# Moving the outer products of the state update, and re-ordering the last two iterations, in an eight-core hybrid recurrent decoder

**Profiler page.** The page is one execution under the profiler, slowest core; times in us unless marked ns, Lnnn a source line. Parts: engine busy times, 40 slices in busy tenths (PEclk is TensorE's granted clock), DMA queues, the critical chain, the costliest instruction groups (busy, mean ns, idle before and its releaser), DMA issues.

```text
span 925.8 us, 23899 instructions; the slowest of 8 cores (915.8 to 925.8 us)
## 1 busy us (share of the span) xinstructions
PE 784.1 (85%) x8246; PEld 524.4 (57%) x8246; DVE 589.8 (64%) x1157; ACT 491.1 (53%) x927; POOL 277.5 (30%) x383
## 2 busy tenths in 40 slices
PE   0576598989989898998989898989989898989774
PEld 0454365765747565574757575765847465665531
DVE  5876736647474754668475656747676765666655
ACT  3383655636355555445555565737366555645443
POOL 7301212222213354453212222222214444541320
PEclk9887779999888988797999999999989989798787
DMA  8994363736245345439662562231314344250302
GB/s 186 188 210 106 49 121 92 127 83 131 85 61 149 110 128 124 145 101 203 223 178 70 170 159 68 93 84 47 113 33 121 102 144 117 70 157 17 106 13 101
DMA packets 112804, 106.14 MB, mean 115 GB/s; under 512 B 78400, under 2 KB 87504, under 8 KB 112288
## 3 DMA queue, kind: packets, MB, share of 16 engines
q1 hardware_dynamic: 98944, 67.41, 24.7%
q0 software_dynamic: 11728, 33.28, 19.7%
q10 hardware_dynamic: 2016, 3.93, 1.2%
HBM read 91.82 MB, written 34.02 MB: 136 GB/s over the span
## 4 chain that ended last, share of the span: by engine, by line
PE 59%; DVE 18%; issue 9%; ACT 6%; DMA 3%; POOL 2%; SPq 1%; DVEq 1%; ACTq 0%; POOLq 0%
PE P_bank L380 40%; PE Q_bank L380 17%; DVE xo L1530 3%; DVE wout L782 2%; DVE S L1450 2%; ACT L2045 2%; PE P_bank L432 1%; ACT gu L1254 1%; DVE S L1456 1%; DMA gF<-scr_g 1%; SPq L1135 1%; DMA scr_g<-g 1%; DVE attG L1413 1%; DVE gb L1444 1%; ACT ga L1241 1%
## 5 line engine op out<-in xcount | busy, mean ns | idle before, releaser
L380 PE MATMUL P_bank<-hT,win 128*128 128x256 bf16 x2432 | 296.5, 279 | 15.4 <-DVE xo L1530 13.6
L380 PEld LDWEIGHTS P_bank<-hT,win 128*128 128x128 bf16 x2432 | 235.2, 100 | 58.1 <-issue 19.6
L380 PE MATMUL P_bank<-wout,mixT 128*128 128x512 bf16 x512 | 134.5, 411 | 46.3 <-ACT gu L1254 32.8
L380 PEld LDWEIGHTS P_bank<-wout,mixT 128*128 128x128 bf16 x512 | 49.2, 103 | 115.6 <-issue 74.6
L380 PE MATMUL P_bank<-win,hT 128*128 128x512 bf16 (+1 forms) x512 | 109.1, 368 | 1.0 <-ACT vtok L1353 1.0
L1711 POOL TENSOR_TENSOR rs<-rs,sz 128x512 f32<-128x512 f32 x48 | 61.1, 1272 | 92.6 <-ACT rs L1340 87.1
L1396 DVE TENSOR_TENSOR hT<-P_bank,pp 128x1024 bf16<-128x1024 bf16 x32 | 39.2, 1225 | 71.1 <-PE P_bank L432 71.1
L380 PEld LDWEIGHTS P_bank<-win,hT 128*128 128x128 bf16 x512 | 52.2, 106 | 41.7 <-issue 20.7
L1656 POOL CAST SbH<-S 128x192 bf16<-128x192 f32 x48 | 17.6, 366 | 171.4 <-DVE S L1456 171.4
L1618 DVE SCALAR_TENSOR_TENSOR mixT<-Q_bank,pp,rs 128x256 bf16<-128x256 f32 x96 | 41.8, 476 | 38.0 <-POOL rs L1711 37.9
L1685 POOL TENSOR_TENSOR zz<-zz,ga 128x512 f32<-128x512 f32 x16 | 18.8, 1177 | 128.8 <-DVE ga L1572 128.7
(11 more groups left out here) (300 smaller groups left out, 1551.9 us busy)
## 6 DMA issues: line engine op xcount, KB each, us to landing
xt<-xp SPq DMA_DIRECT2D x16, 512.0 KB, 7.7
xo<-xp SPq DMA_DIRECT2D x16, 512.0 KB, 5.3
y<-xo SPq DMA_DIRECT2D x16, 512.0 KB, 4.7
xt<-y SPq DMA_DIRECT2D x16, 512.0 KB, 3.8
win<-w_in POOLq DMA_DIRECT2D x14, 512.0 KB, 13.1
xo<-y SPq DMA_DIRECT2D x14, 512.0 KB, 4.9
yp<-xo SPq DMA_DIRECT2D x14, 512.0 KB, 2.8
wout<-w_out POOLq DMA_DIRECT2D x8, 512.0 KB, 12.5
```

The source lines that it names most:

```text
L380: return pe.matmul(out, lhsT=lhsT, rhs=rhs, start=start, stop=stop, skip_group_check=True)
```

**Old kernel.**

| | before |
|---|---|
| median of 3 runs, us | 933.74 (928.53 to 958.31) |
| profiled execution, us | 927.08 |
| its span on the slowest core, us | 925.8 |
| PE busy, us (share) | 784.1 (85%) |
| DVE busy | 589.8 (64%) |
| ACT busy | 491.1 (53%) |
| POOL busy | 277.5 (30%) |
| chain that ended last, PE / DVE / issue / ACT | 59% / 18% / 9% / 6% |
| granted clock of the slowest core | 0.894 |

**Task.**

```python
h = rmsnorm(x, norm_g);  p = h @ w_in
qa, fa, ia, za, qb, kb, vb, zb, rb, uc, zc = split(p)
# HGRN2: 6 heads, 64x64 state;  GLA: 6 heads, 32x64 state;  both per chunk:
#   S_new = exp(b_last) * S + (k * exp(b_last - b))^T v
#   o     = (q * exp(b)) S + causal(q k^T decay) v
o_a = head_rmsnorm(recurrence(silu(qa), k(fa), ia)) * silu(za)
o_b = head_rmsnorm(recurrence(qb, kb, vb, decay(rb))) * silu(zb)
# S5: 16 groups, 64 complex states, scan over time
y_c = gelu(s5(uc));  y_c = y_c * sigmoid(y_c @ w_glu + b_glu);  o_c = y_c * silu(zc)
x   = x + concat(o_a, o_b, o_c) @ w_out
# after two layers: y = rmsnorm(x, final_norm_g); all final states are outputs too
```

**Change tried.** Matrix products U stand ahead of both parts of the output product, instead of between them. At the end (a = 15 is the last block): `y` stands behind `attG` and behind units 0 to 5 of block 14's first output half, on TensorE and in the ring; VectorE and ScalarE are re-ordered to match; the samples' output product of layer 1 is in two parts, one on each side of the last `sums` product; the last block's output product takes units 0 to 5 first, in the order in which they come, then 6 and 7, and its fourth part has a bank of ring Q; the final norms of block 14 and of the samples stand elsewhere.

```diff
+        def RO(kind, o):
+            return Q if kind == "out11" and o == NB - 1 else P
...
-            if a == NB - 1:
-                Q.plan("y", a)
             if ina:
                 for j in range(4):
                     Q.plan("aG%d" % j, a)
+            if a == NB - 1:
+                Q.plan("s_sm", 1)
+                Q.plan("y", a)
...
-                P.plan("out11", o)
+                RO("out11", o).plan("out11", o)
...
         def pe_out_last(o):
+            kinds = ("out00", "out01", "out10", "out11")
...
-            kinds = ("out00", "out01", "out10")
+            for j in range(3):
+                pe.wait_ge(*Q.emptied("o%d" % j, o))
+                for kind in kinds:
+                    if j == 0:
+                        pe.wait_ge(*RO(kind, o).before(kind, o))
+                    part(kind, (j, j + 3))
             pe.wait_ge(sm["mix_c"], 2 * (o + 1))
             for kind in kinds:
-                pe.wait_ge(*P.before(kind, o))
-                part(kind, (6, 7))
-            for j in range(2):
-                pe.wait_ge(*Q.emptied("o%d" % j, o))
-                for kind in kinds:
-                    part(kind, (j, j + 3))
-            pe.wait_ge(*Q.emptied("o2", o))
-            for kind in kinds:
-                part(kind, (2, 5)).then_inc(P.full, 1)
-            pe.wait_ge(*P.before("out11", o))
-            part("out11", (6, 7, 0, 3, 1, 4, 2, 5)).then_inc(P.full, 1)
+                part(kind, (6, 7)).then_inc(RO(kind, o).full, 1)
...
ScalarE, in an iteration
-            if it == NB + 1:
-                act_s_fin()
...
+            if o == NB - 2:
+                act_ystat(o)
             if ina:
                 act_sq(a, 0)
                 act_sq(a, 1)
+            if it == NB + 1:
+                act_s_fin()
...
-            if o == NB - 2:
-                act_ystat(o)
...
VectorE, in an iteration
-            if S9 is not None:
-                dve_s_out(S9)
-            if ina:
+            if S9 == 0:
+                dve_s_out(0)
+            if a == NB - 1:
+                dve_s5(a)
+                dve_attH(a, 0)
+                dve_s5scan(a)
+                dve_carry(a)
+                dve_attH(a, 1)
+            elif ina:
...
+            if ina:
+                dve_attG(a)
             if a == NB - 1:
                 dve_gelu(a)
-            if ina:
-                dve_attG(a)
...
-            if it == NB + 1:
-                dve_s_fin()
...
                 dve_out(o, 1, 1)
+            if it == NB + 1:
+                dve_s_fin()
...
+            if o == NB - 2:
+                dve_yfin(o)
             if ina:
                 dve_mix(a, 0)
...
                 dve_mix(a, 1)
+            if S8 == 1:
+                dve_s_out(1)
...
-            if o == NB - 2:
-                dve_yfin(o)
...
TensorE, in an iteration
+            if ina:
+                pe_attG(a)
             if a == NB - 1:
+                pe_s_sm(1)
+                pe_out(o, 0, ((0, 6),))
                 pe_y(a)
-            if ina:
-                pe_attG(a)
...
             if ino:
                 pe_glu(o)
-            if 0 <= o < NB - 1:
-                pe_out(o, 0, ((0, 6),))
             if ina:
                 pe_U(a)
             if o == NB - 1:
                 pe_out_last(o)
+            elif o == NB - 2:
+                pe_out(o, 0, ((6, 8),))
             elif ino:
-                pe_out(o, 0, ((6, 8),))
+                pe_out(o, 0, ((0, 6), (6, 8)))
...
+            if S8 == 1:
+                pe_s_out(1, (0,))
             if ina:
                 pe_sums(a, 2)
+            if S8 == 1:
+                pe_s_out(1, (1,))
```

More of the change, by code:

```diff
@@ L324, in build @@
                 Q.plan("s_hT", at(it, 2))
-            if at(it, 8) is not None:
-                Q.plan("s_sm", at(it, 8))
+            if at(it, 8) == 0:
+                Q.plan("s_sm", 0)
             if ino:
                 P.plan("out10", o)
-                P.plan("out11", o)
+                RO("out11", o).plan("out11", o)
             if inb:
@@ L624, in part @@
                 for u in us:
-                    ins = mm(P.bank(kind, o)[:, :], mixT[:, u, t * 128:(t + 1) * 128], wout[:, u, hf * 512:(hf + 1) * 512], u == 6, u == 5)
-                return ins
-            kinds = ("out00", "out01", "out10")
+                    ins = mm(RO(kind, o).bank(kind, o)[:, :], mixT[:, u, t * 128:(t + 1) * 128], wout[:, u, hf * 512:(hf + 1) * 512],
+                             u == 0, u == 7)
+                return ins
+            for j in range(3):
[4 more added lines that the diff above has]
+                    part(kind, (j, j + 3))
             pe.wait_ge(sm["mix_c"], 2 * (o + 1))
             for kind in kinds:
-                pe.wait_ge(*P.before(kind, o))
-                part(kind, (6, 7))
-            for j in range(2):
-                pe.wait_ge(*Q.emptied("o%d" % j, o))
-                for kind in kinds:
-                    part(kind, (j, j + 3))
-            pe.wait_ge(*Q.emptied("o2", o))
-            for kind in kinds:
-                part(kind, (2, 5)).then_inc(P.full, 1)
-            pe.wait_ge(*P.before("out11", o))
-            part("out11", (6, 7, 0, 3, 1, 4, 2, 5)).then_inc(P.full, 1)
+                part(kind, (6, 7)).then_inc(RO(kind, o).full, 1)
         def pe_s_hT(l):
@@ L725, in pe_s_sm, with pe_s_out @@
             mm(Q.bank("s_sm", l)[:, 0:96], ones, sbm[:, 96:192], True, True).then_inc(Q.full, 1)
-        def pe_s_out(l):
+        def pe_s_out(l, halves):
             pe.wait_ge(sm["a_mx"], 3 * (l + 1))
             pe.wait_ge(sm["a_mc"], 3 * (l + 1))
-            for hf in range(2):
+            for hf in halves:
                 kind = "s_o%d" % hf
@@ L1311, in act_ystat_last @@
             act.wait_ge(sm["mix_c"], 2 * (o + 1))
-            act.wait_ge(*P.emptied("out%d1" % t, o))
+            act.wait_ge(*RO("out%d1" % t, o).emptied("out%d1" % t, o))
             act.wait_ge(sm["y_fin"], 2 * i)
@@ L1528, in dve_out @@
             r = res(o)
-            dve.wait_ge(*P.filled(kind, o))
-            dve.tensor_tensor(out=r[:, t, hs], in0=P.bank(kind, o)[:, :], in1=r[:, t, hs], op=ALU.add).then_inc(P.done(kind, o), 1)
+            R = RO(kind, o)
+            dve.wait_ge(*R.filled(kind, o))
+            dve.tensor_tensor(out=r[:, t, hs], in0=R.bank(kind, o)[:, :], in1=r[:, t, hs], op=ALU.add).then_inc(R.done(kind, o), 1)
         def dve_qk(b):
@@ L2325, in build @@
                 pe_project("qa", b, QA + 1, 2, "qa")
-            if a == NB - 1:
-                pe_y(a)
             if ina:
                 pe_attG(a)
+            if a == NB - 1:
+                pe_s_sm(1)
+                pe_out(o, 0, ((0, 6),))
+                pe_y(a)
             if inb:
@@ L2349, in build @@
                 pe_out_last(o)
+            elif o == NB - 2:
+                pe_out(o, 0, ((6, 8),))
             elif ino:
-                pe_out(o, 0, ((6, 8),))
+                pe_out(o, 0, ((0, 6), (6, 8)))
             if S2 is not None:
                 pe_s_hT(S2)
-            if S8 is not None:
-                pe_s_sm(S8)
+            if S8 == 0:
+                pe_s_sm(0)
             if ino and o < NB - 1:
@@ L2401, in build @@
                     pe_s_o(sl, j)
-            if S8 is not None:
-                pe_s_out(S8)
+            if S8 == 0:
+                pe_s_out(0, (0, 1))
             if inb:
```

**Predicted.** TensorE was taken to bound the pipeline, with short stalls. About 12 us there, counted as 8 after the give-back, plus 9 us at the end made 17 us off 928.5 to 933.7: likeliest 915 us, range 903 to 928.

**Effect.** The edit saved 4.4% of the run time.

The changed kernel takes 889.06 us (median of 4 runs, 886.28 to 891.35) against 931.13 us for the kernel before: a ratio of 0.9557, 95% interval 0.9503 to 0.9611. That is some 41 us, where 17 were forecast, and outside the range of 903 to 928 us. The ratio goes by fast runs and so leaves out the one run of the kernel before that took 958.31 us.

What follows compares the result with a forecast made beforehand.

Steps and rivals of the forecast that it cites:

- U falls into TensorE's wait for the bank of the second column half: Pipeline: U first, its 0.86 us fill TensorE's 2.05 us stall (32.8 us in sum); state update follows 0.8 to 1 us sooner.
- the 0.8 us per iteration of the forecast: Pipeline: TensorE reaches units 6 and 7 about 0.8 us sooner, as U falls into the stall.
- By 0.8 to 1 us in each iteration, and not by more: Pipeline: state update, output additions and freed banks come 0.8 to 1 us sooner; over 14 iterations about 12 us.
- the term for the pipeline: Gain from U first over 14 iterations: about 12 us, counted as 8 us after part is given back.
- the give-back: Pipeline: a fuller TensorE isn't always fast (six products 1.45 us before the stall, 2.72 after), so 12 us count as 8.
- The cap on it: Pipeline: no more than 0.8 to 1 us of VectorE's 34.2 us, since its gate operations end shortly before U.
- 4 of 12 us are given back by the clock: Pipeline: six products took 1.45 us before the stall, 2.72 after it; so about 12 us count as 8.
- The feared loss of 35 us by a lower clock: Pipeline: filled stalls lower TensorE's clock, costing 35 us less the 17, about 952 us; slower by over 2%: 0.06.
- The end brings 9 us: End of kernel: last output product ends some 8 to 9 us sooner, less about 0.5 us; counted as 9 us.
- One half of the step: End: last output product (10.23 us) starts after the last gate product, near 900 instead of 908.55; 4.90 us waiting goes.
- The other half: End: block 14's output half and attG fill 5.91 us before y; y's gelu not behind attG; outputs some 1.6 us sooner.

**Why the prediction was wrong.**

The main cause of the measured 41 us is VectorE's earlier state update in the pipeline. With the products U moved ahead of the output product in the 14 iterations before the last two, and nothing else changed, the kernel took 896.84 us, a ratio of 0.9639, about 34 us. With U moved in the same way, but VectorE's state update held until six units of the second column half were through, it took 930.33 us, a ratio of 1.0001. On average the update began 7.59 us behind `z` (the small product that marks an iteration) before the change, 5.46 after it and 7.21 when held; the 13 iterations from the third `z` to the last took 679.5, 646.8 and 679.2 us. 13 times the 2.13 us is 28 of the 33 us. On the mean of the eight cores the update began 2.37 us sooner, 13 times of which is 31 of 31 us. Yet such a sum isn't a law: with VectorE's two additions put ahead of the update in the kernel before, the update began 2.03 us later, and the 13 iterations lost 16.5 us and not 26. TensorE feels VectorE's start in its wait for the banks that VectorE's additions empty: of the 21.5 us that TensorE stood longer in the 13 iterations when VectorE was held than with U moved alone, 19.0 are this wait. Of the 33 us, 17.7 are less idle time of TensorE and 14.9 less busy time with the same products, which fits its clock.

The steps of the forecast, one by one:

- *U falls into TensorE's wait for the bank of the second column half, and VectorE's state update and what stands behind it come sooner.* The second half is right. The first is not what happened: that wait fell from 30.8 to 1.3 us in the 13 iterations, but TensorE now stands 13.3 us in front of U, mostly for banks that VectorE's `attG` empties, and 6.6 us more in front of the gate product. What is left of the saving there, 9.6 us, is near the 0.8 us per iteration of the forecast.
- *By 0.8 to 1 us in each iteration, and not by more, because VectorE comes free of the gate's operations only shortly before U ends.* This is the step that failed: the term for the pipeline was 12 us, 8 after the give-back, and measured about 34 with U moved alone. The cap on it holds in the iteration that the forecast showed, in which VectorE's two gate operations `mixT` took 2.41 us, against 1.08 in an ordinary iteration, so that VectorE was late by itself and waited 0.97 us for U:

```profile
419.84 2.41 DVE L1426 SCALAR_TENSOR_TENSOR mixT<-ga,szc 128x256 bf16<-128x256 f32 x2 [0.24 <-DVE ga L1419]
423.22 0.35 DVE L1450 TENSOR_TENSOR S<-S,Q_bank 128x192 f32<-128x192 f32 x1 [0.97 <-PE Q_bank L380]
```

In the other 12 it waited 0.85 us once and 2.06 to 4.25 us eleven times. The waits had it all along: 34.2 us in 13 times is 2.6 us each. The sum of the waits had been set aside for a sample of one, and the sample was an outlier. Sized by the waits, the term would have been some 34 us, and it measured 33. That the two agree so closely is in part luck: 14.9 of the 33 us are clock, which no sum of waits holds, and the update's start came 28 us sooner in all, not 34.
- *4 of 12 us are given back by the clock.* The sign was wrong. The six slow products that the forecast went by (2.72 us against 1.45) stood right behind a stall of 2.05 us, not in a full stretch, and in an ordinary iteration the six behind the stall took 1.46 us like the six ahead of it. TensorE's busy time in the 13 iterations fell from 621.2 to 606.3 us with the same products, 14.9 us in our favour. That most of this came with VectorE's earliness and not from TensorE's new order by itself is shown by the run with U moved and VectorE held: its busy time was 617.9 us. Closing part of the hole with unused products, with VectorE left as it was, brought 0.7% (925.11 us, 0.9897 to 0.9966), so the hole has a clock price of its own, a small one. The feared loss of 35 us by a lower clock did not come.
- *The end brings 9 us.* It brought 4.8 us in the traces of the slowest cores (97.0 to 92.2 us behind the last `z`; 97.1 to 90.5 on the mean of the eight cores), about 4 us when made alone (0.9958) and 7.8 on top of U moved alone. One half of the step held: from the last block's attention outputs to the end it went from 36.8 to 27.1 us, 9.7 us less, of which 8.2 are the start of the last output product, 11.4 us behind these outputs instead of 19.6, since it no longer waits for the gate. The other half failed: the attention outputs were to come 1.6 us sooner and came 5.0 us later behind `z` (65.1 against 60.2). `y` came 4.0 us later (50.6 against 46.5), behind twelve output products that took 4.27 us. Idle time ahead of an operation was taken to be free for 12 products, though the operation's last operand came 3 us before they were through. With `y` put back ahead of them it was on time (46.7), but the gate product of block 14 then stood behind them (52.7 us behind `z`, against 48.4 before the change), the attention outputs came only 1.2 us sooner, and the kernel took the same time (0.9582). What sets that stretch was not settled.

The Trainium skill, page "PSUM — Partial Sum Buffer", section "Engine vs sequencer instructions", says that the queues of ScalarE and VectorE are strictly first in, first out and that TensorE's matmuls start and complete in program order. The traces agree: in an ordinary iteration before the change, U started at 569.47 us, right behind the six products that had stood 2.05 us for a bank which U doesn't use, and VectorE stood 2.28 us in front of U while the additions and scans behind it stood too.

**What to carry to other kernels.**

A short operation that feeds a second engine should not be queued behind one that can stand for a third; moving 0.6 us of work gave 34 us here, because the receiver's whole queue moved. As a first estimate, size such a move by the sum of the waits of the engine that is fed (34.2 us), not by how much the stalled engine gains and not by one iteration; where one iteration disagrees with the mean, look at two more. It is an estimate from this one case: with VectorE's two additions put ahead of the state update, its wait for U was gone as well, and the kernel was 19 us slower (948.48 us). And work put into an idle stretch delays the operation for which the engine stood if it ends behind that operation's last operand, here by some 3 us; that this delay costs time was not shown.

**What the runs showed of the hardware.**

More work on TensorE made the kernel faster: 4 unused products of 128x512 in each of 14 iterations, which cut TensorE's waits for the bank of the second column half from 32.8 to 19.3 us (from 2.05 to 1.18 in one iteration), gave 925.11 us against 931.04. TensorE's time at the low level (1.2 GHz) between `z` and the attention outputs fell from 27.3 to about 10 us in the 13 iterations from the third `z` on. The Trainium skill, page "TensorE: Matmul & The Clock Gate", section "What's actually happening", says that the default state is throttled and that activity releases the throttle; this run agrees. Yet a stretch without a gap isn't by that a fast one. In the kernel before, in two windows of one iteration, TensorE was busy throughout and granted half the clock in the first (length, busy us and instructions of PE, PEld, DVE, ACT, POOL, granted clock, DMA share, GB/s):

```profile
433.00:443.00 10.00, 10.00 (x88) 5.01 (x83) 4.81 (x10) 3.48 (x7) 1.02 (x5) 0.51 0.74 173
443.00:455.00 12.00, 12.00 (x145) 10.05 (x144) 7.08 (x10) 9.04 (x15) 3.46 (x3) 0.98 0.61 207
```

Ahead of that stretch TensorE had stood 0.74 and 1.52 us for VectorE's additions. Over the 13 iterations the time at the low level during the attention outputs was about 30 us before the change and about 9 after it (mean of the eight cores 26.5 and 10.3), when most of these waits were gone (20.3 us to 5.5). Whether these waits cause the low stretches is not shown, and they are not the whole of it: with VectorE held they summed to 26.6 us, and the time at the low level there was 21.5 us (mean of the eight cores 14.5). Only the hole in front of the second column half was filled to test it.
